# Half of the out-projection of a GLA and RWKV-7 block moved ahead of its last stage, with some steps reordered

### What does this kernel compute?

```
h = rms_norm(x, norm_mix_g);  z = h @ w_in
o_gla  = gla_mixer(z[..., :N_GLA_COLS], ...)                  # 512 wide
o_rwkv = rwkv7_mixer(z[..., N_GLA_COLS:], ...)                # 512 wide, ends with:
    y = (y - mean) * rsqrt(var + eps) * ln_g + ln_b
    y = (y + bonus * v) * gate
x = x + concat([o_gla, o_rwkv], -1) @ w_out                   # out-projection, 1024 x 1024
x = x + memory_cross_attention(rms_norm(x), rms_norm(mem), wq, wkv, wo)
x = x + swiglu_ffn(rms_norm(x), w_gate_up, w_down)
return rms_norm(x, norm_final_g)
```

### What does the change do?

The GLA rows of the out-projection (the first 512 of 1024 rows of w_out, with `og`) no longer wait for the tail. A new class `GlaRows` rounds `og` and two weight units on ScalarE in `finish`, takes their rests on VectorE there, and TensorE multiplies them in `finish` and `close` (24 matmuls of 128x512 into banks 4 and 5), in the places where memory products stood; of these three now come later. The banks are kept over the barrier, and the tail adds the RWKV half to them: two units instead of four. The two GLA units are loaded where units 8 and 9 were (the order of two units is swapped by `source`), and two more units, those of `q0`, are issued before the tail: their slots come free when `GlaRows` has split its own.

In `close` the bias, the gate and the gain are multiplied out ahead of it, in `finish`: `bonus*v`, plus `ln_b`, times gate, and gate times `ln_g`. What is left after the roots is a reciprocal, a product and a sum; one product with the gate is ahead of them. ScalarE squares ahead of the memory piece that it copies and rounds, and TensorE makes the variances behind one memory product and three GLA matmuls.

In the loop, `chunk_h` of chunk c moves from `removal(c)` in the next pass to the end of pass c, ahead of `turn_keys`, into bank 5 (bank 0 for chunk 0), and one of the two idle matmuls there is dropped. `keep_h` follows it on VectorE; `removal(c)` now waits for `keep_h(c)`.

```diff
...
-FIN_PE = ("removal", "chunk_h", "removed", "state", "outputs")
+FIN_PE = ("chunk_h", "removal", "removed", "state", "outputs")
...
-CLOSE_DVE = ("centred", "inv_std", "normed", "gained", "bonus_v", "with_bias", "with_bonus", "written")
+CLOSE_DVE = ("bonus_v", "with_bias", "bonus_gated", "gates_gained", "centred", "gained", "inv_std", "normed", "written")
...
+GLA_ACT = ("rows_hi", "w_hi0", "w_hi1a", "w_hi1")
+GLA_DVE = ("rows_lo", "w_lo0", "w_lo1a", "w_lo1")
+GLA_UNITS = 2
...
+class GlaRows:
...
+        ring.source = {self.first + 1: self.first + 2, self.first + 2: self.first + 1}
+        for n in range(GLA_UNITS):
+            ring.freed[self.first + n] = self.by_dve, done_by(GLA_DVE, f"w_lo{n}")
+    def lend_shared(self):
...
+    def raw(self, engine, n):
+        return self.ring.unit(engine, self.first + n, HALF)
+    def round(self, act):
+        copy = self.nc.scalar.copy
+        copy(self.hi[:, :, :], self.og).then_inc(self.by_act, 1)
+        copy(self.w_hi[0][:, :, :], self.raw(act, 0)).then_inc(self.by_act, 1)
+        for m in range(2):
+            copy(self.w_hi[1 + m][:, :, :], self.raw(act, 1)[:, 2 * m:2 * m + 2, :]).then_inc(self.by_act, 1)
+    def rests(self, dve):
+        tt = self.nc.vector.tensor_tensor
+        dve.wait_ge(self.by_act, done_by(GLA_ACT, "rows_hi"))
+        tt(self.lo[:, :, :], self.og, self.hi[:, :, :].bitcast(F32), ALU.subtract).then_inc(self.by_dve, 1)
+        dve.wait_ge(self.by_act, done_by(GLA_ACT, "w_hi0"))
+        tt(self.w_lo[0][:, :, :], self.raw(dve, 0), self.w_hi[0][:, :, :].bitcast(F32), ALU.subtract).then_inc(self.by_dve, 1)
+        for m in range(2):
+            dve.wait_ge(self.by_act, done_by(GLA_ACT, ("w_hi1a", "w_hi1")[m]))
+            tt(self.w_lo[1 + m][:, :, :], self.raw(dve, 1)[:, 2 * m:2 * m + 2, :], self.w_hi[1 + m][:, :, :].bitcast(F32),
+               ALU.subtract).then_inc(self.by_dve, 1)
+    def product(self, pe, out, n, some):
+        pe.wait_ge(self.by_dve, done_by(GLA_DVE, f"w_lo{n}"))
+        for f in some:
+            whi, wlo = self.weights(self.w_hi, n, f), self.weights(self.w_lo, n, f)
+            for m, (a, w) in enumerate(((self.hi, whi), (self.lo, whi), (self.hi, wlo))):
+                self.nc.tensor.matmul(out, a[:, f, :], w, start=(f == 0 and m == 0), stop=False)
...
             self.act_prep(c, "up")
+        if c == 2:
+            pe.wait_ge(t.fin_dve, at(FIN_DVE, "keep_h", 0))
         for n in range(RH // 2):
...
             ins = mm(bank[rows(h), 5, (h // 2) * P + RN:(h // 2 + 1) * P], t.tok["a"][c % HELD][:, s], px[:, h, :],
                      start=True, stop=True)
         ins.then_inc(t.fin_pe, 1)
+    def chunk_h(c):
         if c:
-            pe.wait_ge(t.fin_dve, at(FIN_DVE, "state_sum", c - 1))
+            pe.wait_ge(memory.by_dve, done_by(MEM_DVE, f"added{c - 1}_0"))
         for h in range(RH):
             s = slice(h * RN, (h + 1) * RN)
-            ins = mm(bank[:, 4, s], t.ak[c % HELD][:, h, :], t.tok["v"][c % HELD][:, s], start=True, stop=True)
+            ins = mm(bank[:, chunk_h_bank(c), s], t.ak[c % HELD][:, h, :], t.tok["v"][c % HELD][:, s], start=True, stop=True)
         ins.then_inc(t.fin_pe, 1)
...
         outputs(c)
-        memory.product(pe, LAST, 0, 1)
+        gla_rows.product(pe, bank[:, 4, :], 0, (0, 1))
     def close(c):
         pe.wait_ge(t.fin_act, at(FIN_ACT, "keep_y", c))
...
-        memory.product(pe, LAST, 1, 0)
+        memory.product(pe, LAST, 0, 1)
+        gla_rows.product(pe, bank[:, 4, :], 0, (2,))
         pe.wait_ge(t.close_act, at(CLOSE_ACT, "centred_sq", c))
         mm(bank[:, 7, :], const["pair_ones"], flat2(t.ysq[:, :, :]), start=True, stop=True).then_inc(t.close_pe, 1)
-        memory.product(pe, LAST, 1, 1)
+        gla_rows.product(pe, bank[:, 4, :], 0, (3,))
+        gla_rows.product(pe, bank[:, 5, :], 1, range(4))
+        for e in range(2):
+            memory.product(pe, LAST, 1, e)
         for _ in range(4):
             mm(bank[:, 0, :], const["ident"], k.idle, start=True, stop=True)
...
             keys.bonus(nxt)
-            for _ in range(2):
-                mm(bank[:, 0, :], const["ident"], k.idle, start=True, stop=True)
+        chunk_h(c)
+        if nxt is not None:
+            for _ in range(1):
+                mm(bank[:, 1, :], const["ident"], k.idle, start=True, stop=True)
...
     def finish(c):
         keep_w(c)
+        act.wait_ge(t.core_pe, at(CORE_PE, f"left{LEVELS[-1]}_b", c))
+        gla_rows.round(act)
         keep_u(c)
         memory.keep(act, LAST, 0)
         act.wait_ge(t.fin_pe, at(FIN_PE, "outputs", c))
         copy(t.y[:, :, :], t.flat(1)).then_inc(t.fin_act, 1)
     def close(c):
+        act.wait_ge(t.close_dve, at(CLOSE_DVE, "centred", c))
+        fn(t.ysq[:, :, :], t.y[:, :, :], ACT.Square).then_inc(t.close_act, 1)
         memory.keep(act, LAST, 1)
         memory.round_w(act, LAST, 1)
-        act.wait_ge(t.close_dve, at(CLOSE_DVE, "centred", c))
-        fn(t.ysq[:, :, :], t.y[:, :, :], ACT.Square).then_inc(t.close_act, 1)
         act.wait_ge(t.close_pe, at(CLOSE_PE, "variances", c))
         fn(t.yroot[:, :, :], t.flat(7), ACT.Sqrt, scale=1.0 / RN, bias=k.eps[:, 2:3]).then_inc(t.close_act, 1)
...
+        tt(y, y, t.gates[:, :, :], ALU.mult).then_inc(t.close_dve, 1)
         memory.rest_w(dve, LAST, 1)
         dve.wait_ge(t.close_act, at(CLOSE_ACT, "roots", c))
         recip(t.yroot[:, :, :], t.yroot[:, :, :]).then_inc(t.close_dve, 1)
         own_close("inv_std")
         tt(y, y, t.yroot[:, :, :], ALU.mult).then_inc(t.close_dve, 1)
         own_close("normed")
-        tt(y, y, wide(par["rwkv_ln_g"], P), ALU.mult).then_inc(t.close_dve, 1)
-        tt(t.bonus[:, :, :], t.bonus[:, :, :], t.v[:, c], ALU.mult).then_inc(t.close_dve, 1)
-        own_close("bonus_v")
-        tt(y, y, wide(par["rwkv_ln_b"], P), ALU.add).then_inc(t.close_dve, 1)
-        own_close("with_bias")
-        tt(y, y, t.bonus[:, :, :], ALU.add).then_inc(t.close_dve, 1)
-        own_close("with_bonus")
-        tt(t.r, y, t.gates[:, :, :], ALU.mult).then_inc(t.close_dve, 1)
+        tt(t.r, y, t.bonus[:, :, :], ALU.add).then_inc(t.close_dve, 1)
         for e in range(2):
             memory.add(dve, LAST, e)
+    def keep_h(c):
+        dve.wait_ge(t.fin_pe, at(FIN_PE, "chunk_h", c))
+        nc.vector.tensor_copy(t.hu[:, :, :].rearrange("p h n -> p (h n)"), bank[:, chunk_h_bank(c), :]).then_inc(t.fin_dve, 1)
     def enter(c):
-        dve.wait_ge(t.fin_pe, at(FIN_PE, "chunk_h", c))
-        nc.vector.tensor_copy(t.hu[:, :, :].rearrange("p h n -> p (h n)"), bank[:, 4, :]).then_inc(t.fin_dve, 1)
         if c:
             dve.wait_ge(t.fin_dve, at(FIN_DVE, "state", c - 1))
         tt(t.entry[:, :, :], t.state[:, :, :], wide(t.mid[c % HELD][:, :], RN), ALU.mult).then_inc(t.fin_dve, 1)
                     memory.norm_gain(dve, 0)
                 if nxt is not None:
                     keys.decays(nxt)
+        keep_h(c)
         if c:
...
     def finish(c):
         memory.rest_w(dve, LAST, 0)
         enter(c)
+        own_close = lambda name: dve.wait_ge(t.close_dve, at(CLOSE_DVE, name, c))
+        bonus, gates = t.bonus[:, :, :], t.gates[:, :, :]
+        dve.wait_ge(t.prep_act, at(PREP_ACT, "bonus", c))
+        tt(bonus, bonus, t.v[:, c], ALU.mult).then_inc(t.close_dve, 1)
+        own_close("bonus_v")
+        tt(bonus, bonus, wide(par["rwkv_ln_b"], P), ALU.add).then_inc(t.close_dve, 1)
+        dve.wait_ge(t.prep_act, at(PREP_ACT, "gates", c))
+        own_close("with_bias")
+        tt(bonus, bonus, gates, ALU.mult).then_inc(t.close_dve, 1)
+        own_close("bonus_gated")
+        tt(gates, gates, wide(par["rwkv_ln_g"], P), ALU.mult).then_inc(t.close_dve, 1)
+        gla_rows.rests(dve)
     nc.vector.memset(t.state[:, :, :], 0.0).then_inc(t.zeroed, 1)
...
             @block.tensor
...
             def _(act):
-                rwkv_scalar(nc, act, k, t, memory)
...
     def unit(self, engine, n, width):
...
-        at_unit, last_unit, used, n_units, n_used = {}, {}, {}, MEM_PIECES // 2, 0
+        at_unit, last_unit, used, n_units, n_used = {}, {}, {}, MEM_PIECES // 2 + GLA_UNITS, 0
         first_unit = n_units
-        blocks = [(f"{name}{n}", KD * HALF // UNIT) for name in ("out", "q", "wo") for n in range(2)]
+        blocks = [(f"out{n}", (KD * HALF // UNIT) - 1) for n in range(2)]
+        blocks += [(f"{name}{n}", KD * HALF // UNIT) for name in ("q", "wo") for n in range(2)]
...
-                def rows_times(step, stationary, b, width=HALF):
+                def rows_times(step, stationary, b, width=HALF, begun=False):
                     hi, lo = stationary
-                    units, per = KD * width // UNIT, UNIT // width
+                    units, per = len(hi) * width // UNIT, UNIT // width
                     for i in range(units):
                         n = at_unit[step] + i
                         whi, wlo = weights(n, width)
...
-                            dve("mix_lo1")
```

(17 more changed lines are left out.)

68 lines of the change are left out of this document (48 added, 20 removed).

### What did one profiled run look like?

One profiled execution on the slowest core, in us unless ns is written; L12 is line 12 of the kernel. 1 busy time (PEld: TensorE's weight loads), 2 busy tenths in 40 slices (PEclk: granted clock), 3 DMA queues, 4 the chain that ended last, 5 costly groups with the idle time before them and its releaser, 6 DMA issues. The chain is left out here.

```text
span 770.4 us, 14230 instructions; the slowest of 8 cores (747.7 to 770.4 us)
## 1 busy us (share of the span) xinstructions
PE 701.2 (91%) x6044; PEld 584.4 (76%) x6044; DVE 405.0 (53%) x510; ACT 351.2 (46%) x499; POOL 197.5 (26%) x326
## 2 busy tenths in 40 slices
PE   4799999999999978889999999998885888899995
PEld 3688898878778767669788797888873566688884
DVE  3440311124276474555675776743216753788884
ACT  3634211122354344655655565522224543687773
POOL 1522413212114380334271643615000000000000
PEclk9896979999999997878999999998788888999998
DMA  8304111201002104400003002110313991599980
GB/s 261 127 30 121 55 56 55 82 28 56 28 28 83 35 4 127 159 12 5 12 6 121 10 12 75 51 17 7 113 55 110 304 350 56 219 296 338 342 332 28
DMA packets 34225, 81.00 MB, mean 105 GB/s; under 512 B 20449, under 2 KB 21618, under 8 KB 27378
## 3 DMA queue, kind: packets, MB, share of 16 engines
q1 hardware_dynamic: 34162, 80.09, 32.0%
HBM read 78.50 MB, written 1.57 MB: 104 GB/s over the span
## 5 line engine op out<-in xcount | busy, mean ns | idle before, releaser
L422 PE MATMUL banks<-proj_h_hi,proj_w_hi 128*128 128x512 f32 (+2 forms) x344 | 132.8, 386 | 5.5 <-DVE proj_h_lo L760 3.0
L422 PE MATMUL banks<-proj_h_hi,proj_w_lo 128*128 128x512 f32 (+2 forms) x344 | 130.0, 378 | 0.0
L422 PE MATMUL banks<-proj_h_lo,proj_w_hi 128*128 128x512 f32 (+2 forms) x344 | 129.8, 377 | 0.0
L612 POOL TENSOR_TENSOR proj_w_lo<-proj_w,proj_w_hi 128x512 fp32r<-128x512 f32 x54 | 71.6, 1348 | 168.3 <-ACT proj_w_hi L472 168.1
L2355 DVE TENSOR_TENSOR tail_w_lo<-ring,tail_w_hi 128x2048 fp32r<-128x2048 f32 x45 | 102.3, 2290 | 22.9 <-ACT tail_w_hi L2271 22.8
L2271 ACT CAST tail_w_hi<-ring 128x2048 fp32r<-128x2048 f32 x45 | 85.8, 1913 | 28.8 <-PE tail_bank L2151 19.3
L472 ACT CAST proj_w_hi<-proj_w 128x512 fp32r<-128x512 f32 x54 | 30.8, 619 | 117.0 <-PE banks L422 117.0
L422 PEld LDWEIGHTS banks<-proj_h_hi,proj_w_hi 128*128 128x128 f32 x344 | 70.5, 205 | 17.0 <-issue 4.0
L422 PEld LDWEIGHTS banks<-proj_h_hi,proj_w_lo 128*128 128x128 f32 x344 | 70.3, 204 | 10.8
L422 PEld LDWEIGHTS banks<-proj_h_lo,proj_w_hi 128*128 128x128 f32 x344 | 70.5, 205 | 10.0 <-issue 0.2
L2148 PE MATMUL tail_bank<-tail_w_hi,tail_a_hi 128*128 128x512 f32 (+1 forms) x128 | 50.3, 398 | 9.2 <-ACT tail_w_hi L2271 7.0
(11 more groups left out here) (371 smaller groups left out, 1445.1 us busy)
## 6 DMA issues: line engine op xcount, KB each, us to landing
ring<-in_units SPq DMA_DIRECT2D x53, 1024.0 KB, 11.8
proj_w<-in_w_in SPq DMA_DIRECT2D x27, 512.0 KB, 3.3
z_rwkv<-in_x SPq DMA_DIRECT2D x8, 512.0 KB, 12.3
consts<-in_consts SPq DMA_DIRECT2D x1, 512.0 KB, 15.6
shared<-raw_blocks SPq DMA_DIRECT2D x8, 64.0 KB, 2.1
solved_blocks<-shared SPq DMA_DIRECT2D x8, 64.0 KB, 1.9
rwkv_hu_wt<-in_mem SPq DMA_DIRECT2D x1, 512.0 KB, 5.3
rwkv_abk<-in_mem SPq DMA_DIRECT2D x1, 512.0 KB, 6.4
```

What stands on the lines that cost most here:

```text
L422: mm = nc.tensor.matmul(bank[:, u, h, 0:width], a[:, u, kt, :], b[:, kt, cols], start=(kt == 0 and m == 0), stop=(kt == KD - 1 and m == 2))
L612: nc.gpsimd.tensor_tensor(w_lo[:, n % 2, ks], w[:, n % RAW, ks], w_hi[:, n % 2, ks].bitcast(F32), ALU.subtract).then_inc(w_split, 1)
```

### What were the times without the change?

| | us |
|---|---|
| time, median of 2 runs | 776.47 (773.84 to 779.11) |
| the profiled execution, its own time | 772.22 |
| its span on the slowest core (core 1) | 770.4 |
| spans of the 8 cores | 747.7 to 770.4 |
| TensorE busy, of the span | 701.2 (91%) |
| VectorE, ScalarE, GpSimd busy | 405.0, 351.2, 197.5 |

### Faster or slower?

New time over old: 0.977, so faster.

| | before | after |
|---|---|---|
| time, median of all runs of the comparison, us | 779.82 (10 runs) | 758.79 (12 runs) |
| ratio, 95% interval | | 0.977 (0.970 to 0.984) |
| profiled execution, its own time, us | 772.22 | 758.46 |
| spans of the 8 cores, us | 747.7 to 770.4, mean 757.4 | 744.2 to 756.7, mean 752.0 |
| mean granted clock of the cores | 0.93 to 0.95 | 0.92 to 0.94 |

On two chips, both kernels run side by side again, the ratio was 0.989 (0.984 to 0.994) and 0.988 (0.985 to 0.991); the forecast, 762.9 / 772.22, is 0.988.

The account below looks back on a forecast made before the run. It took TensorE's queue to bound the loop until another chain is late, waits to decide finish and close, and a late transfer the tail. Loop -1.5, finish 0, close -0.4, tail -7.4 make -9.3: 776.47 to 767 us, range 757 to 775.

Parts of the forecast that it names:

- Tail: After the barrier: residual sum no longer behind unit 13's late transfer, starting at 11.3 to 11.9, not 19.1; taken -7.4 us.
- Rival C: Tail: the transfers come too late again, unit 13 landing at 605; only -1.9 is left, 774.6 us; chance 0.10.
- Close: Before the barrier: VectorE's sums end sooner, but TensorE's idle matmuls now hold the barrier; -0.4 us.
- Finish: Stage after the loop: added products, rests and roundings fit under idle time; taken 0, up to +1 us.
- the clock: TensorE's granted clock from finish to the tail: bounds 0 and -3.5 us, taken 0.
- Loop: Chunk loop: dropped idle matmuls give at most -5.6 us, partly lost to waits for gathered blocks; taken -1.5.
- rival D: Loop: TensorE waits longer for gathered blocks and loses its clock, 4 us a pass, 791 with all six; chance 0.07.
- Rival A: TensorE owns the loop (-5.6 us) and the clock comes back (-3): -16.4 in all, 760 us; chance 0.18.
- Rival B: Loop: GpSimd's solve pays 0.41 us for `entered` in each of six passes: -6.8 in all, 769.7 us; chance 0.12.

Follow-up runs that it names:

- order_early_cast: Kernel before, residual sum taken ahead of the rests of units 12 and 13, unit 12's cast still ahead of it, nothing moved out of the tail: ratio 0.991.
- q0_late: Changed kernel, but units 12 and 13 of the query product issued only in the tail, as before: ratio 1.002 to the kernel before.
- order_only: Kernel before, with only the casts and rests of units 12 and 13 put behind the residual sum in the tail: ratio 1.000.
- combined: Changed kernel with chunk_h behind the removal, two idle matmuls in the loop, none in close, and the sum ahead of unit 13's rest: ratio 0.986 to kernel before.
- chunk_h_back: Changed kernel with the loop as before (chunk_h behind the removal, two idle matmuls): ratio 0.985 to the kernel before, 0.986 when repeated.
- two_idle: Changed kernel with the second idle matmul put back ahead of turn_keys: ratio 0.989 to the kernel before.
- after_again: Changed kernel, unchanged, run again on a second chip: ratio 0.989 to the kernel before.

### Why was the prediction right, and where not?

**Tail: right in size, half right in cause.** -7.2 to -7.8 was forecast; core 1 gave 19.1 - 11.4 = 7.7, the mean core 6.8, and the feed-forward part starts 6.7 earlier, so nothing was given back. That the sum stands behind a rest that it doesn't need is shown by order_early_cast. That units 12 and 13 must also come earlier is shown by q0_late, where the same queue with late units gives nothing. The prediction took the sum as the thing that counts; order_only and combined show that it is not: the query product waits for its casts, or the scaling of its result for the next units' rests. Rival C fell, as units 12 and 13 had landed 0.2 and 2.8 us into the tail; the forecast had them needed at 4.4 and 6.3.

**Close: right mechanism, small term.** The idle matmuls end last, 2.5 us behind VectorE, as forecast (2 to 3). The gain of 0.4 was worked out for core 1, whose close was the shortest (14.8 from the means to the tail); it gave 0.7, the mean core 2.0 (16.0 to 14.0).

**Finish: wrong.** It was taken at 0, and gave +0.6 on core 1 (17.9 + 16.7 to 19.5 + 15.7) and +1.8 on the mean of the five kernels with the move and one idle matmul. The waits there are as long as before, as `removed` waits less and `removal` more; but the mean core spends 17.6 to 21.3 us of this stage at half clock in the five kernels with the move, against 11.5 to 16.5 in the eight whose loop is as before. chunk_h_back undoes it (35.0, 35.4), so it belongs to the loop's new order, not to the rounding of the GLA rows. In two_idle, with the move and both idle matmuls, `finish` is 35.9, 16.2 of it at half clock, so the dropped idle matmul has a part in it. For the clock the prediction took 0 from `finish` to the tail. That came out by luck: in the first profiles the half-clock time of `finish` rose from 11.5 to 20.0 us on the mean core, and that from the means to the sum fell from 11.9 to 4.7.

**Loop: wrong step, small error.** The -1.5 was 0 beside the kernel before, and +1.5 beside the kernels with chunk_h back. The step that failed is that a pass which meets the gathered blocks merely loses its gain to the wait. It can lose more: over all the profiles TensorE went to 1.2 GHz in 72 of the 95 passes (2 to 5) that began with 1 us or more of idle time there, and in none of the 353 others. That was rival D, with a chance of 0.07; it came in 60 of 160 passes, at a price of 1 to 2.5 us each and not 4, so beside the kernel before it takes the loop's gain and no more. Rival A's full gain shows only on cores such as 3, with 4.5 in four passes; that the first comparison's 758.79 lies nearest to A's 760 is luck, as the loop as a whole gave nothing. The waits had also been read too long. The earlier trace rows are those of the queue that feeds TensorE; the engine itself stood idle at this join for 1.18 us in chunk 3 and 2.54 in chunk 7 of core 1, and for 0.03 at most in the six others.

**Rival B fell.** The solve of a middle chunk takes as long as before, 14.46 us after 14.48. Its operations beside `keep_h` and `entered`, core 1 after (compare):

```profile
462.01 0.29 POOL L1797 TENSOR_TENSOR shared<-shared 64x50 f32<-64x50 f32 x1
...
464.51 0.32 POOL L1797 TENSOR_TENSOR shared<-shared 64x36 f32<-64x36 f32 x1
```

The operation on 50 elements that took 1.15 takes 0.29 now that the copy from PSUM is beside it; the second one after it, beside two-input products, takes 1.03 instead, so the solve is no shorter. The one beside `entered` takes 0.32, where this shape takes 0.25 undisturbed. The place of two-input work does count, in the last chunk, whose solve grew from 10.4 to 11.4:

```profile
528.76 0.28 POOL L1794 TENSOR_TENSOR shared<-shared 64x14 f32<-64x14 f32 x1
529.12 1.07 POOL L1797 TENSOR_TENSOR shared<-shared 64x14 f32<-64x14 f32 x1
```

The last of these takes 0.21 elsewhere. A rest of a memory weight on VectorE, with two inputs from SBUF, had come to stand beside it:

```profile
528.89 1.23 DVE L978 TENSOR_TENSOR mem_early_w_lo<-ring,mem_early_w_hi 128x1024 fp32r<-128x1024 f32 x1
```

The Trainium skill, page "SBUF — State Buffer", section "Who interferes with whom", has it so: a VectorE instruction with two SBUF inputs contends with a GpSimd instruction that reads SBUF, one with at most one such input doesn't. The trace agrees for the rest (1.07 in place of 0.21) and for the copy (0.29). `entered` has two SBUF inputs as well, and cost the one operation that began beside it 0.07 (0.32 in place of 0.25), not its 0.41; so the prediction had wrong which instruction would stand beside what, and what `entered` costs.

**The sum.** On the mean core: loop 0, finish +1.8, close -2.0, tail -6.8, together -7.0, against 8.5 to 8.8 between the runs; 1.5 to 1.8 us are not accounted for. The errors of loop and finish (+3.3) and of the tail (+0.6) are partly cancelled by that of the close (-1.6), so the forecast of -9.3 (ratio 0.988) meets the two later comparisons better than its steps deserve, and is half of the first one.

### What carries over to other kernels?

When a late transfer heads the chain, ask who stands behind it in which queue, and then who is next: an earlier sum gave nothing until the next product's casts and rests were earlier too. A shorter queue on the engine that sets the period moves its idle time to the next wait, and if the clock falls there the saving can cost more than it gave; count the granted clock by pass before taking out what looks idle. Idle matmuls at the end of a stage are worth keeping only while nothing real waits for them.

### What did the runs show of the hardware?

TensorE's half-clock stretches behind waits at one line came on some cores and not on others, by the same program: in pass 4 of the kernels with the move in 26 of 40 cases. The second of the three chips ran a part of what follows the residual sum at 0.81 in all four kernels; the third did not. The stretches come in pairs of cores: 77, 77, 68, 68, 82, 82, 76 and 76 us on cores 0 to 7 in after_again, and 141 and 142 us on cores 6 and 7 alone in chunk_h_back, on the first chip. The Trainium skill, page "TensorE: Matmul & The Clock Gate", section "Seeing it yourself", tells of a peak-current limit at 13/16 when three or more cores of a die run dense matmuls; 0.81 is that figure. But all eight cores ran the same program where the stage stayed at 1.00, so here it was a matter of the chip too, and in chunk_h_back two cores of a die had it while the other two did not.
